# Moving the mix of the two attention softmaxes from VectorE to GpSimd in a two-block transformer kernel

**Profiler page.** How to read it: one execution, slowest core, us unless ns; L and a number is a source line. 1 busy time by engine, 2 the same in 40 slices (tenths; PEclk the granted TensorE clock), 3 DMA queues, 4 the chain that set the end, 5 groups by cost and what they waited for, 6 DMA issues and landing times.

```text
span 2809.6 us, 34145 instructions
## 1 busy us (share of the span) xinstructions
PE 2583.8 (92%) x14347; PEld 1721.9 (61%) x14347; DVE 1009.6 (36%) x1699; ACT 749.9 (27%) x1235; POOL 663.0 (24%) x198
## 2 busy tenths in 40 slices
PE   8999989889999999888998889889998899999998
PEld 7766777777888543333323333347676866788887
DVE  3357866765231311011011110123467453360332
ACT  3257543624222110000100001032452222421212
POOL 3310553625543000000000000023132012344442
PEclk9999979989999999999999999999998799999999
DMA  4310213203235799999999999974210033332232
GB/s 166 105 31 26 95 62 105 76 2 135 90 106 210 295 404 428 428 429 428 429 428 429 428 429 429 428 296 143 69 63 4 17 113 97 113 112 90 91 104 75
DMA packets 131764, 562.50 MB, mean 200 GB/s; under 512 B 7400, under 2 KB 88752, under 8 KB 103864
## 3 DMA queue, kind: packets, MB, share of 16 engines
q1 hardware_dynamic: 130776, 554.43, 50.2%
q0 software_dynamic: 864, 6.29, 0.6%
HBM read 548.58 MB, written 12.11 MB: 200 GB/s over the span
## 4 chain that ended last, share of the span: by engine, by line
PE 71%; DMA 14%; DVE 8%; ACT 4%; issue 2%; POOL 1%; SPq 0%; DVEq 0%; ACTq 0%; POOLq 0%
DMA S<-in_w_up 11%; PE PS L2280 8%; PE PS L612 7%; PE PS L614 7%; PE PS L613 7%; PE PS L2247 7%; PE PS L2230 2%; PE PS L3599 2%; PE PS L3602 2%; PE PS L3601 2%; PE PS L3432 2%; PE PS L2291 1%; PE PS L2750 1%; DMA r_block<-low_parts 1%; PE PS L621 1%
## 5 line engine op out<-in xcount | busy, mean ns | idle before, releaser
L2247 PE MATMUL PS<-S 128*64 128x512 f32 x2048 | 457.3, 596 | 73.2 <-DMA S<-in_w_up 68.4
L612 PE MATMUL PS<-r_block,r_block 128*128 128x512 f32 x992 | 399.0, 402 | 9.2 <-POOL r_block L2615 5.2
L613 PE MATMUL PS<-r_block,r_block 128*128 128x512 f32 x992 | 386.8, 390 | 0.0
L614 PE MATMUL PS<-r_block,r_block 128*128 128x512 f32 x960 | 374.9, 391 | 0.0
L2247 PEld LDWEIGHTS PS<-S 128*64 128x64 f32 x2048 | 140.8, 137 | 380.5 <-issue 247.2
L2615 POOL TENSOR_TENSOR r_block<-S,r_block 128x2048 fp32r<-128x2048 f32 x55 | 258.7, 4704 | 466.5 <-ACT r_block L2603 456.0
L492 POOL TENSOR_TENSOR r_block<-S,r_block 128x2048 fp32r<-128x2048 f32 x48 | 222.7, 4640 | 460.9 <-ACT r_block L484 251.0
L2476 POOL TENSOR_TENSOR S<-S 128x1024 f32<-128x1024 f32 x4 | 9.5, 2408 | 974.2 <-DVE S L2464 974.2
L2280 PE MATMUL PS<-S 128*64 128x512 f32 x1024 | 225.6, 597 | 5.9 <-DMA S<-in_w_down 2.7
L612 PEld LDWEIGHTS PS<-r_block,r_block 128*128 128x128 f32 x992 | 186.8, 188 | 55.5 <-issue 9.8
L613 PEld LDWEIGHTS PS<-r_block,r_block 128*128 128x128 f32 x992 | 186.9, 188 | 42.3 <-issue 5.0
(11 more groups left out here) (522 smaller groups left out, 4035.3 us busy)
## 6 DMA issues: line engine op xcount, KB each, us to landing
S<-in_w_gate SPq DMA_DIRECT2D x64, 2048.0 KB, 18.0
S<-in_w_up SPq DMA_DIRECT2D x64, 2048.0 KB, 21.0
S<-in_w_down SPq DMA_DIRECT2D x64, 2048.0 KB, 25.6
S<-in_w_in SPq DMA_DIRECT2D x57, 1024.0 KB, 5.4
S<-in_w_up SPq DMA_DIRECT2D x16, 1024.0 KB, 5.5
S<-in_w_down SPq DMA_DIRECT2D x16, 1024.0 KB, 4.9
S<-decay_rows SPq DMA_DIRECT2D x8, 1024.0 KB, 7.0
S<-in_w_out SPq DMA_DIRECT2D x8, 1024.0 KB, 5.2
```

Of the source, the lines that this page charges most:

```text
L612: pe.matmul(out, wh, r32(HT[:, dc, :]), start=(dc == 0), stop=False)
L613: pe.matmul(out, wh, r32(low[:, dc, :]), start=False, stop=False)
L614: mm = pe.matmul(out, wl, r32(HT[:, dc, :]), start=False, stop=(dc == DC - 1))
L2247: mm = pe.matmul(PS[c * CAP:(c + 1) * CAP, 2 + 2 * m + g, :], XE[:, 2 * q + r, e * CAP:(e + 1) * CAP], w[:, r, 1024 * g + 512 * c:1024 * g ...
```

**Starting point.**

| | us |
|---|---|
| median of 3 runs | 2810.93 (2808.93 to 2839.99) |
| the profiled execution's own time | 2811.42 |
| its span, first to last instruction | 2809.6 |
| TensorE's mean granted clock | 0.969 of full |
| busy: PE, DVE, ACT, POOL | 2583.8, 1009.6, 749.9, 663.0 |

**Computes.**

```python
def block(qblk):                      # 128 queries
    sc = jnp.einsum('bqhtd,bkhtd->bhtqk', qblk, k).astype(jnp.float32) * scale   # t = 0, 1
    pr = jax.nn.softmax(sc, axis=-1)
    pd = pr[:, :, 0] - lam * pr[:, :, 1]
    return jnp.einsum('bhqk,bkhe->bqhe', pd.astype(v.dtype), v)
```

**Change tried.** The mix is made in two GpSimd instructions: the second softmax's exponentials are scaled in place by the two per-row factors (first sum, and a coefficient that DVE has made from -lam and the reciprocal of the second), and the first softmax's are added. GpSimd waits for the coefficient, for its own scaling, and from step 2 on for the transposes of step i-2. DVE keeps the reciprocals and the coefficient, which is now a TENSOR_SCALAR of 128x1 and no longer reads the sum; its three waits around the mix go with the mix. The 32 steps stand in GpSimd's list behind the splits of v and ahead of the split of `("g", 0, 0)`. PE's and ACT's lists are as they were.

```diff
-    "ot_low 2, t_cs 8",
+    "at_part 32, ot_low 2, t_cs 8",
...
             for kind, n in (("qk", 8), ("v", 4)):
                 for j in range(n):
                     split_pool(pool, (kind, j))
+            for i in range(A_STEPS):
+                first, second, mixed = pr[:, i % 2, 0, :], pr[:, i % 2, 1, :], pd[:, i % 2, :]
+                pool.wait_ge(*count("at_coef", i + 1))
+                pool.tensor_scalar(second, second, sums[:, i, 0:1], coef[:, i:i + 1], ALU.mult, ALU.mult)\
+                    .then_inc(sem("at_part"), 1)
+                pool.wait_ge(*count("at_part", i + 1))
+                if i >= 2:
+                    pool.wait_ge(*count("at_turned", i - 1))
+                pool.tensor_tensor(mixed, first, second, ALU.add).then_inc(sem("at_pd"), 1)
             split_pool(pool, ("g", 0, 0))
             pool.wait_ge(*count("an_scaled", AH))
...
-                dve.scalar_tensor_tensor(coef[:, i:i + 1], sums[:, i, 0:1], nlam, rcp[:, i, 1:2],
-                                         ALU.mult, ALU.mult).then_inc(sem("at_coef"), 1)
-                dve.wait_ge(*count("at_coef", i + 1))
-                if i >= 2:
-                    dve.wait_ge(*count("at_turned", i - 1))
-                dve.scalar_tensor_tensor(pd[:, i % 2, :], pr[:, i % 2, 1, :], coef[:, i:i + 1], pr[:, i % 2, 0, :],
-                                         ALU.mult, ALU.add).then_inc(sem("at_pd"), 1)
+                dve.tensor_scalar(coef[:, i:i + 1], rcp[:, i, 1:2], nlam, None, ALU.mult).then_inc(sem("at_coef"), 1)
```

**Outcome.** Run time went up by 0.83%.

The changed kernel takes 2835.41 us in the median of 20 executions, beside 2812.24 for the kernel before in as many: slower by under 1%, ratio 1.0083 with a 95% interval from 1.0055 to 1.0111. The forecast was 2832, from 2820 to 2850, and a change within 2%.

A forecast was written before the change was run, and what follows sets the result against it. The prediction took a ring of waits through the attention's mix, not one busy engine, to bound the stage. A longer lap adds 19 us and the moved split 2.1, so 21 us more: 2832, range 2820 to 2850.

The forecast's parts named there:

- The ring through the mix: Attention: transposes, values, scores, maxima, mix; one lap makes two steps and grows from 5.45 to 6.82 us.
- The addition: Attention, on GpSimd: TENSOR_TENSOR of 128x512 taken as 1.10 us, between 1.06 and 1.13.
- The scaling: Attention, on GpSimd: TENSOR_SCALAR with two factors per row taken as 0.90 us, between 0.47 and 1.06.
- PE's own hand-overs: Attention, start to start on PE: transposes to values 0.59 us, values to next scores 1.09; PE alone 2.74 a step.
- second ring: Attention: ring over the exponentials and ACT's copy, nearly as long; leaves the mix's ring 0.23 us slack in four steps.
- The count: Attention: 30 steps, as the first two only fill the ring, by 0.63 us each, 19 us more.
- The clock: Attention, rival: TensorE's clock falls as PE idles; 45 us more through the whole stage, 2847 through a third; 5%.
- The moved split: Behind the attention: split of ("g", 0, 0) now follows the last mix and delays the next tile, 2.1 us more.
- DVE held by GpSimd: Attention, rival: GpSimd holds up DVE's negative maxima L954; at worst 18 us more, 2850; 8%.
- GpSimd too short to matter: Attention, rival: GpSimd's two instructions take 0.74 us or less and the stage gets no slower, 2807 to 2813; 4%.
- GpSimd much slower: Attention, rival: small GpSimd instructions slower than their rows say, scaling 2 us; 18 us more, 2850; 3%.
- DVE's relief: Attention: DVE loses the mix L967, 0.75 us in each of 32 steps, 24 us of busy time.

The follow-up runs named there:

- open_dve: Kernel before with transposes, copy and values one step later in every list, and ACT copying before its exponentials; mix on VectorE: 2803.09 us, ratio 0.9965.
- no_scale: Changed kernel without GpSimd's scaling of the second softmax; addition and moved split stay: 2818.68 us, ratio 1.0006.
- active_early: Changed kernel with the split of ("g", 0, 0) ahead of the mixes and two extra matmuls ahead of each set of transposes: 2832.18 us, ratio 1.0068.
- active: Changed kernel with two extra PE matmuls of 128x512 ahead of each set of transposes: 2834.43 us, ratio 1.0063.
- split_late: Kernel before with only the split of ("g", 0, 0) moved behind the last mix, which DVE still makes: 2816.68 us, ratio 1.0041.
- neg_two: Changed kernel with the negative maxima made by two TENSOR_SCALARs of 128x1 instead of one of 128x2: 2834.97 us, ratio 1.0052.
- open_pool: Changed kernel with early split, transposes, copy and values one step later, and ACT copying before its exponentials: 2808.36 us, ratio 0.9966.
- deep_dve: Kernel before, mix on VectorE, with transposes, copy and values one step later in every list: 2815.50 us, ratio 1.0020.
- open_pool_two: open_pool with the negative maxima made by two TENSOR_SCALARs of 128x1 instead of one of 128x2: 2806.54 us, ratio 0.9971.

**Why the prediction was right, point by point.**

**The ring through the mix.** Right in every member; transposes waiting for GpSimd, and four steps of 14.25 us were forecast, 13.96 measured. The terms were off in both directions. The addition was put at 1.10, bounded by 1.06 and 1.13, and took 1.26: outside the bounds. The row it came from (L1459) multiplies a block by a spread column, and this one adds two whole blocks; a quarter of the four times larger form was no bound from above either. The scaling was put at 0.90 and took 0.77. Their sum, 2.00 forecast, was 2.03. And PE's own hand-overs were 0.50 (229.55 to 230.05) and 0.98 (to 231.03), not 0.59 and 1.09. The trace of the kernel before has both pairs:

```profile
206.84 0.66 PE L751 MATMUL PS<-S 128*128 128x128 f32 x4 [0.50 <-DVE S L967]
207.22 0.97 PEld L760 LDWEIGHTS PS<-S 128*128 128x128 f32 x8
207.33 1.06 PE L760 MATMUL PS<-S 128*128 128x128 f32 x8
208.32 1.13 PE L739 MATMUL PS<-S 64*128 64x512 f32 x4
...
215.86 0.97 PEld L760 LDWEIGHTS PS<-S 128*128 128x128 f32 x8 [0.17 <-ACT S L848]
```

At 206.84 the values follow after 0.49 and the scores after 0.99. At 215.27, the step that the prediction read, the weight loads of the values wait 0.17 us for ACT's copy, and the distances are 0.59 and 1.09. So it is in all 24 steps between 180 and 250 us: 0.49 or 0.50 and 0.99 in the 5 where the values' weight loads don't wait for L848, 0.59 to 0.83 and 1.09 in the 19 where they do. The prediction had taken a wait of the second ring for time of PE's own. Two of its figures are off by this. PE alone needs 0.50 + 0.98 + 1.06 = 2.54 us a step, not 2.74, so the stage could gain some 12 us and not 6; open_dve, with 10.37 in four steps where 4 x 2.74 would be 10.96, gained ten. And the mix's ring in the kernel before was 2 x 5.25 + 0.61 = 11.11, with 0.63 us of slack in four steps and not 0.23. In the forecast of 14.25 the 0.40 too much for these two in four steps, and the 0.26 too much for the scaling, were set against 0.32 too little for the addition and 0.06 in the smaller hand-overs; that only 0.3 was left is in part luck. no_scale confirms the mechanism to 0.05 us in four steps.

**The count.** 30 steps by (13.96 - 11.74) / 4 = 0.555 make 16.7 us. Measured between attentions with the same stretches at 1.2 GHz it is 17.6 (active_early and the kernel before, one at the start of each) and 17.3 (active with 114.2 and split_late with 96.9, none). Forecast were 19.

**The clock.** Forecast as a rival at 5%, and as a check "granted clock of the stage 0.98". This failed: it was 0.92, and cost some 4 us more than in the kernel before. The rival's place and reason were right, its price by stretches too (three short ones and a longer start, not a third of the stage); what was wrong is that I set many short pauses against it. So the attention's 21.7 us are some 17.5 of the ring and 4 of the clock, and 19 came near by two errors of opposite sign. That the total of 2832 hit within 4 us is luck to that extent.

**The moved split.** Forecast 2.1 us, measured 2.08 in the distance from the last values to the first copy. split_late adds that the clock can make it 3.7, as it did in four of the five profiles with this wait.

**DVE held by GpSimd.** Forecast at 8%, with the laps missing each other by 0.7 us. In the changed kernel four of 32 were held, the worst for 0.59 us, all in the time that the ring leaves. "L954 still 0.17" was wrong by these four. As a cost of this change the rival falls (neg_two); as a mechanism it is real (open_pool).

**GpSimd too short to matter, and GpSimd much slower.** Both fall: 2.03 us against at most 0.74 for the first and some 3 for the other.

**DVE's relief.** 21.5 us less busy, worth nothing: in the kernel before the second ring bound, as the prediction's slack of the mix's ring said. deep_dve shows it, since opening the mix's ring leaves four steps at 11.74.

**What to carry to other kernels.**

Where engines with fixed lists wait for each other in a ring, an operation's price is its latency in the ring, not the load that it takes off an engine: draw the ring first, with the distances from start to start, and only then ask who is busy. Moving work to an idle but slower engine can pay only behind an order that keeps its result off the ring (here it broke even at best, in open_pool_two), and a second ring of nearly the same length may then be the bound. When reading distances from start to start, look whether the second instruction waited: a wait for another ring looks like the engine's own time. And where the wait is TensorE's, count its clock: pauses of one or two microseconds a lap can bring it down.

**What the hardware showed that I had not expected.**

- A TENSOR_SCALAR of 128x2 on DVE (0.17 us) that starts inside GpSimd's addition is held to its end, up to 1.09 us; the same as two of 128x1 is never held in 128 instructions, 78 of which start inside a GpSimd instruction. Nor is the RECIPROCAL of 128x2 (0.17 us at most in open_pool). TENSOR_REDUCE out of PSUM, which also runs beside GpSimd (227.50 us in the changed kernel), took 1.23 us as ever.
- TensorE's clock fell to 1.2 GHz three times in the middle of a stage in which PE never paused longer than 2.1 us at a time; with two extra matmuls ahead of each set of transposes it did not fall once there (active).
- GpSimd takes 1.26 us to add two blocks of 128x512, and 1.06 us to multiply one by a spread column.
